# Four key tiles at once, and the norm weight carried in each row of x

## What was changed

All four key tiles are carried through the slices together, and the second pass is gone. The first number of each row of `x_keys` is the norm weight of that row, so ScalarE and VectorE read it from the same tile as x; the transfer of `norms` is issued later, from ScalarE's queue. The split of weights follows a list in which value slices 0 and 1 stand between key slices 5, 6 and 7; a value slice waits for the key products of its slice. The warm-up goes from 10 to 19 calls.

```diff
-SPLIT = (W_K, W_VV)
...
-        x_raw = [sb(f"x_raw{i}", [P, TK], F32, s_x) for i in range(4)]
+        x_gain = [sb(f"x_raw{i}", [P, 1 + TK], F32, s_x) for i in range(4)]
...
+        x_raw = [t[:, 1:1 + TK] for t in x_gain]
...
-            sp.dma_start(gains[:, :, :], norms).then_inc(id_in, 16)
...
-            for n in range(len(SPLIT) * KT):
-                p, k = SPLIT[n // KT], n % KT
+            for p, k in SPLITS:
                 if p == W_K:
                     pool.wait_ge(kw_in[k], 16)
+                elif k == KT - 1:
+                    pool.wait_ge(k1_ps, PAIRS)
                 else:
                     if k == 0:
                         pool.wait_ge(*panel_in(p))
...
-            act.wait_ge(id_in, 16)
             for k in range(KT):
+                gain = x_gain[k % len(x_raw)][:, 0:1]
                 act.wait_ge(x_in[k], 16)
...
-                    A(x_hi[:, k, :], x_raw[k % len(x_raw)][:, :], ACT.Copy, scale=g_pre[:, k:k + 1]).then_inc(xhi_made, 1)
+                    A(x_hi[:, k, :], x_raw[k % len(x_raw)][:, :], ACT.Copy, scale=gain).then_inc(xhi_made, 1)
...
+            act.dma_start(gains[:, :, :], norms).then_inc(id_in, 16)
...
+                if k in (5, 6):
+                    weights_left(W_VV, k - 5)
 
             rs2 = rs_key[:, 0:NKEY].rearrange("p (a b) -> p a b", a=2)
+            for k in range(2, KT - 1):
+                weights_left(W_VV, k)
             dve.wait_ge(k1_ps, 2)
             V.tensor_copy(*key_tile(1)).then_inc(k_raw, 1)
-            for k in range(4):
-                weights_left(KT + k)
             dve.wait_ge(rs_made, 1)
+            dve.wait_ge(k1_ps, 3)
             V.tensor_tensor(*key_tile(2), rs2, ALU.mult).then_inc(k_left, 1)
-            weights_left(KT + 4)
+            weights_left(W_VV, KT - 1)
+            dve.wait_ge(k1_ps, PAIRS)
+            V.tensor_tensor(*key_tile(3), rs2, ALU.mult).then_inc(k_left, 1)
...
             for k in range(1, KT - 1):
                 pe.wait_ge(xhi_made, k + 2)
-                pe.wait_ge(whi_made, k + 1)
-                for ct in range(3):
+                pe.wait_ge(whi_made, split_upto(W_K, k))
+                for ct in range(PAIRS):
                     key_products(ct, k, 0)
...
-            for ct in range(3):
+            for ct in range(PAIRS):
                 for n in range(3):
                     t = key_products(ct, KT - 1, n)
                 t.then_inc(k1_ps, 1)
-            for k in range(KT):
-                for n in range(3):
-                    t = key_products(3, k, n)
-                t.then_inc(kw_used, 1)
-                for c in ((0, 1), (2,))[k - 1] if 1 <= k < 3 else ():
+                for c in ((), (0, 1), (2,), ())[ct]:
...
-                    pe.wait_ge(k_left, 1 if n < 6 else PAIRS)
+                    pe.wait_ge(k_left, n // 2 - 1)
...
-WARM_START, WARM_NORM = 10, 10
+WARM_START, WARM_NORM = 19, 10
...
+SPLITS = [(W_K, k) for k in range(6)] + [(W_VV, 0), (W_K, 6), (W_VV, 1), (W_K, 7)] + [(W_VV, k) for k in range(2, KT)]
+
+
+def split_upto(p, k):
+
+    return SPLITS.index((p, k)) + 1
```

More of the change, by code:

```diff
@@ L98, in dram @@
         return nc.dram_tensor(name, shape, dt, kind=kind).ap()
-    x_keys = dram("x_keys", [KT, P, TK])
+    x_keys = dram("x_keys", [KT, P, 1 + TK])
     x_before = dram("x_before", [P, D])
@@ L316, in _ @@
                 if k:
-                    sp.dma_start(x_raw[k % len(x_raw)][:, :], x_keys[k]).then_inc(x_in[k], 16)
+                    sp.dma_start(x_gain[k % len(x_raw)][:, :], x_keys[k]).then_inc(x_in[k], 16)
                 sp.dma_start(kw[:, k, :], w_key[k]).then_inc(kw_in[k], 16)
                 if k == 0:
-                    sp.dma_start(x_raw[0][:, HALF:TK], x_keys[0, :, HALF:TK]).then_inc(x_late, 16)
+                    sp.dma_start(x_raw[0][:, HALF:TK], x_keys[0, :, 1 + HALF:1 + TK]).then_inc(x_late, 16)
             for p in (W_VV, W_SG, W_Q, W_U, W_A, *range(W_G, NPANEL)):
@@ L454, in _ @@
             act.preload_act_table_set("natural_log_exp_and_others")
-            act.dma_start(x_raw[0][:, 0:HALF], x_keys[0, :, 0:HALF]).then_inc(x_in[0], 16)
-            act.wait_ge(id_in, 16)
+            act.dma_start(x_gain[0][:, 0:1 + HALF], x_keys[0, :, 0:1 + HALF]).then_inc(x_in[0], 16)
             for k in range(KT):
+                gain = x_gain[k % len(x_raw)][:, 0:1]
                 act.wait_ge(x_in[k], 16)
                 if k == 0:
-                    A(x_hi[:, 0, 0:HALF], x_raw[0][:, 0:HALF], ACT.Copy, scale=g_pre[:, 0:1]).then_inc(xhi_made, 1)
+                    A(x_hi[:, 0, 0:HALF], x_raw[0][:, 0:HALF], ACT.Copy, scale=gain).then_inc(xhi_made, 1)
                     act.wait_ge(x_late, 16)
-                    A(x_hi[:, 0, HALF:TK], x_raw[0][:, HALF:TK], ACT.Copy, scale=g_pre[:, 0:1]).then_inc(xhi_made, 1)
+                    A(x_hi[:, 0, HALF:TK], x_raw[0][:, HALF:TK], ACT.Copy, scale=gain).then_inc(xhi_made, 1)
                 else:
-                    A(x_hi[:, k, :], x_raw[k % len(x_raw)][:, :], ACT.Copy, scale=g_pre[:, k:k + 1]).then_inc(xhi_made, 1)
+                    A(x_hi[:, k, :], x_raw[k % len(x_raw)][:, :], ACT.Copy, scale=gain).then_inc(xhi_made, 1)
                 if k > len(x_sq):
@@ L550, in _ @@
                 A(t, t, ACT.Sigmoid).then_inc(sig_made, 1)
-            act.dma_start(x_str[:, :, :], x_keys.rearrange("k p t -> p k t")[:, :, H0:H0 + NQ]).then_inc(stream_in, 16)
+            act.dma_start(x_str[:, :, :], x_keys.rearrange("k p t -> p k t")[:, :, 1 + H0:1 + H0 + NQ]).then_inc(stream_in, 16)
             act.preload_act_table_set("natural_log_exp_and_others")
@@ L596, in _, with weights_left @@
             V = nc.vector
[L597 to L602, removed]
+            def weights_left(p, k):
+                dve.wait_ge(whi_made, split_upto(p, k))
+                V.tensor_tensor(w_lo[:, k, :], panel(p, KT)[:, k, :], w_hi[:, k, :].bitcast(F32), ALU.subtract
                                 ).then_inc(wlo_made, 1)
@@ L607, in _ @@
                     dve.wait_ge(xhi_made, k + (2 if part.stop == TK else 1))
-                    V.scalar_tensor_tensor(x_lo[:, k, part], x_raw[k % len(x_raw)][:, part], g_pre[:, k:k + 1],
+                    V.scalar_tensor_tensor(x_lo[:, k, part], x_raw[k % len(x_raw)][:, part], x_gain[k % len(x_raw)][:, 0:1],
                                            x_hi[:, k, part].bitcast(F32), ALU.mult, ALU.subtract).then_inc(xlo_made, 1)
                     if part.start == 0:
-                        weights_left(k)
+                        weights_left(W_K, k)
                 dve.wait_ge(sq_made, k + 1)
@@ L630, in _ @@
                 V.tensor_tensor(dst, dst, rs2, ALU.mult).then_inc(k_left, 1)
[L631 to L634, removed]
             dve.wait_ge(masks, 1)
@@ L666, in _ @@
             dve.wait_ge(before_ps, 1)
+            dve.wait_ge(id_in, 16)
             V.tensor_tensor(h[:, :, NAP + 1:NH], bank(0)[:, 0:KT * BT * HALO].rearrange("p (k c) -> p k c", k=KT),
@@ L884, in _ @@
                 pe.wait_ge(xhi_made, c + 1)
-                for ct in range(3):
+                for ct in range(PAIRS):
                     key_products(ct, 0, 0, (c,))
                 pe.wait_ge(xlo_made, c + 1)
-                for ct in range(3):
+                for ct in range(PAIRS):
                     key_products(ct, 0, 1, (c,))
                 pe.wait_ge(wlo_made, 1)
-                for ct in range(3):
-                    key_products(ct, 0, 2, (c,))
+                for ct in range(PAIRS):
+                    t = key_products(ct, 0, 2, (c,))
+            t.then_inc(kw_used, 1)
             for k in range(1, KT - 1):
                 pe.wait_ge(xhi_made, k + 2)
-                pe.wait_ge(whi_made, k + 1)
-                for ct in range(3):
+                pe.wait_ge(whi_made, split_upto(W_K, k))
+                for ct in range(PAIRS):
                     key_products(ct, k, 0)
                 pe.wait_ge(xlo_made, k + 2)
-                for ct in range(3):
+                for ct in range(PAIRS):
                     key_products(ct, k, 1)
-                pe.wait_ge(wlo_made, k + 1)
-                for ct in range(3):
-                    key_products(ct, k, 2)
+                pe.wait_ge(wlo_made, split_upto(W_K, k))
+                for ct in range(PAIRS):
+                    t = key_products(ct, k, 2)
+                t.then_inc(kw_used, 1)
             pe.wait_ge(xlo_made, KT + 1)
-            pe.wait_ge(wlo_made, KT)
-            for ct in range(3):
+            pe.wait_ge(wlo_made, split_upto(W_K, KT - 1))
+            for ct in range(PAIRS):
                 for n in range(3):
@@ L927, in _ @@
                 elif n > NCH:
-                    pe.wait_ge(k_left, 1 if n < 6 else PAIRS)
+                    pe.wait_ge(k_left, n // 2 - 1)
                 for k in range(KT):
                     if n == 0:
-                        pe.wait_ge(wlo_made, KT + k + 1)
+                        pe.wait_ge(wlo_made, split_upto(W_VV, k))
```

(2 more changed lines are left out.)

## The computation

```python
h = rms_norm(x, g_mix_pre)
a, u, v, q, k, vv, gates = jnp.split(h @ w_in, IN_SPLITS, axis=-1)
...
g = jax.nn.sigmoid(gates.reshape(B, T, N_BRANCH, D_MODEL))
mixed = jnp.sum(g * br, axis=2) @ w_out
x = x + rms_norm(mixed, g_mix_post)
f, conv_state = conv_ffn(rms_norm(x, g_ffn_pre), conv_prefix, w_up, conv_w, conv_b, w_down)
x = x + rms_norm(f, g_ffn_post)
```

## Baseline

| what | value |
|---|---|
| time, median of 3 runs | 391.65 us (390.76 to 391.93) |
| profiled execution, its time and its span | 389.61 us, 387.9 us |
| spans of the eight cores | 385.9 to 387.9 us |
| mean granted TensorE clock | 0.997 to 0.998 of full |
| busy share of PE, DVE, ACT, POOL | 97%, 50%, 31%, 15% |
| L1158, PE, products of 128x128 by 128x131, f32 | 704 in 80.2 us |

### One profiled run, no edit

How to read it: one execution, slowest core, us unless ns; L and a number is a source line. 1 busy time by engine, 2 the same in 40 slices (tenths; PEclk the granted TensorE clock), 3 DMA queues, 4 the chain that set the end, 5 groups by cost and what they waited for, 6 DMA issues and landing times.

```text
span 387.9 us, 6867 instructions; the slowest of 8 cores (385.9 to 387.9 us)
## 1 busy us (share of the span) xinstructions
PE 377.7 (97%) x2886; PEld 347.1 (89%) x2886; DVE 195.5 (50%) x429; ACT 121.6 (31%) x227; POOL 59.6 (15%) x102
## 2 busy tenths in 40 slices
PE   7999999999999999999999999999999999999993
PEld 6888788888799998988899999989999999999992
DVE  2894289900118568778675534231755556530003
ACT  3760211011123344534563540025433223330000
POOL 4240151000131111135521000013000000000000
PEclk9999999999999999999999999999999999999999
DMA  5789310580272319999666399995988986668801
GB/s 178 279 326 305 122 57 27 166 269 0 91 266 81 138 29 321 320 174 235 236 216 218 91 180 271 323 331 179 290 294 291 286 302 210 244 202 303 292 2 55
DMA packets 11758, 79.50 MB, mean 205 GB/s; under 512 B 2592, under 2 KB 3744, under 8 KB 7248
## 3 DMA queue, kind: packets, MB, share of 16 engines
q1 hardware_dynamic: 7776, 74.74, 58.8%
q10 hardware_dynamic: 3296, 2.56, 3.7%
q0 software_dynamic: 656, 1.76, 1.2%
HBM read 77.82 MB, written 1.24 MB: 204 GB/s over the span
## 4 chain that ended last, share of the span: by engine, by line
PE 77%; issue 13%; POOL 3%; DVE 2%; ACT 1%; DMA 1%; SPq 0%; POOLq 0%; DVEq 0%; ACTq 0%
PE ps L1158 21%; PE ps L949 14%; PE ps L878 12%; PE ps L933 12%; PE ps L1174 10%; PE ps L1140 4%; POOL soft_hi L421 2%; DMA ring<-w_key 1%; PE ps L1048 1%; PE ps L1020 1%; PE ps L1038 1%; DVE sub L798 1%; PE ps L946 0%; PE ps L920 0%; PE ps L940 0%
## 5 line engine op out<-in xcount | busy, mean ns | idle before, releaser
L1158 PE MATMUL ps<-h,ring 128*128 128x131 f32 x704 | 80.2, 275 | 0.3 <-ACT h L568 0.3
L1158 PEld LDWEIGHTS ps<-h,ring 128*128 128x128 f32 x704 | 79.8, 189 | 0.7 <-issue 0.5
L949 PE MATMUL ps<-h,ring 128*128 128x131 f32 (+2 forms) x640 | 79.8, 280 | 0.0
L949 PEld LDWEIGHTS ps<-h,ring 128*128 128x128 f32 x640 | 74.7, 189 | 4.7 <-issue 3.0
L1174 PE MATMUL ps<-g_t,ring 128*128 128x129 f32 x352 | 39.5, 274 | 0.0
L1174 PEld LDWEIGHTS ps<-g_t,ring 128*128 128x128 f32 x352 | 39.4, 191 | 0.0
L580 ACT ACTIVATE conv<-up_x,conv_p 128x131 f32<-128x131 f32 x44 | 19.5, 489 | 47.9 <-DVE up_x L829 47.9
L839 DVE SCALAR_TENSOR_TENSOR conv<-up_x,conv_p,conv 128x131 f32<-128x131 f32 x88 | 27.4, 353 | 13.9 <-ACT conv L580 13.2
L421 POOL TENSOR_SCALAR soft_hi<-soft 128x520 fp32r<-128x520 f32 x16 | 15.0, 937 | 80.0 <-DVE soft L751 80.0
L523 ACT ACTIVATE soft<-zb 128x520 f32<-128x520 f32 x16 | 10.2, 638 | 51.8 <-DVE zb L711 51.8
L933 PE MATMUL ps<-w_lo,x_hi 128*128 128x512 f32 x64 | 25.3, 396 | 0.0
(11 more groups left out here) (178 smaller groups left out, 531.9 us busy)
## 6 DMA issues: line engine op xcount, KB each, us to landing
ring<-w_in SPq DMA_DIRECT2D x11, 2048.0 KB, 15.3
ring<-w_up SPq DMA_DIRECT2D x11, 2048.0 KB, 9.6
ring<-w_dn SPq DMA_DIRECT2D x8, 1408.0 KB, 7.7
ring<-w_br SPq DMA_DIRECT2D x3, 2048.0 KB, 9.1
ring<-w_out SPq DMA_DIRECT2D x2, 2048.0 KB, 12.6
x_raw<-x_keys SPq DMA_DIRECT2D x7, 513.0 KB, 9.3
ring<-w_key SPq DMA_DIRECT2D x8, 256.0 KB, 9.8
x_str<-x_keys ACTq DMA_DIRECT2D x1, 524.0 KB, 13.8
```

Source lines behind the costliest of these rows:

```text
L949: t = M(out, w[:, k, ct * P:(ct + 1) * P], x[:, k, cols], start=(k == 0), stop=(k == count - 1))
L1158: t = M(tiles(UP_BANKS[n % 4], 2, NQ)[:, i, :], panel(p, KT)[:, k, (2 * (n % 2) + i) * P:(2 * (n % 2) + i + 1) * P], h2[:, k, :], start=(k ...
```

## Measured

The edit saved 0.52% of the run time.

The changed kernel took 389.79 us (median of 8 runs, lowest 389.15) against 392.12 us for the kernel before beside it (lowest 390.71). Without the one slow run on either side (439.56 and 440.88 us), the ratio is 0.9948, with a 95% interval of 0.9931 to 0.9965, about 2.0 us; the two medians differ by 2.3 us. The spread shrank too: the other runs of the changed kernel lie between 389.15 and 390.09 us, those of the kernel before between 390.71 and 393.45 us.

What follows compares the result with a forecast made beforehand. TensorE was taken as the bound, busy 97% of the span; with values starting at 55.0 or 54.2 instead of 55.23 us, a gain of 0.2 to 1.0 us, it predicted 391.1 us, range 389.9 to 392.5.

Steps and rivals of the forecast that it cites:

- fixed price of 46.5 us: Key products up to the first value product: 44.43 + 2.1 = 46.5 us at full pace; no key product added or removed.
- doubles its pace on the way and ends at 8.46 us: Warm-up before the key products: 38 instructions end at 8.46 us on core 6, so values start at 55.0, not 55.23 us.
- the pace would double after 26 instructions: Warm-up: 0.232 us each at first, then 12 at 0.114 us; doubling after 19 would start the values at 54.2 us.
- the key slice which waits behind the value panel just fits: Key slice 6: the value panel lands at the latest at 40.9 us, and the slice starts at 42 us.
- A gain of 0.2 to 1.0 us: Whole kernel: values start at 55.0 or 54.2 us instead of 55.23 us, so 0.2 to 1.0 us gained.
- the likeliest case, a change within 0.3%: Whole kernel: time within 0.3% of before, chance 0.63, against 0.25 for faster and 0.12 for slower.
- 1.7 us of half pace behind 1.3 us of wait: Start of the key products on core 6 before: about 1.7 us lost to slow TensorE, 1.3 us to the wait.
- inputs don't bind with four tiles: Key stage: four tiles need a slice every 5.6 instead of 4.2 us, so inputs don't hold TensorE up.
- work back to back in the kernel before: Between the first key product and the value products, TensorE always has work; it is busy for 97% of the span.
- the norm transfer costs its 0.43 us of issue: Start of the kernel: moving the 16 KB transfer out of the first weights' way saves 0.43 us of issue.

## Looking back

### Why the prediction had the mechanism right and the size wrong

The main cause of the gain is time that TensorE no longer loses around the first key products: the gap ahead of them, and the half pace of the first of them. With the short warm-up (20 instructions) TensorE idled until the first slice was ready, for 0.9 to 2.2 us in the two traces of the kernel before and for up to 3.1 us in its variants, and on 17 of 40 core traces several of the first products ran at about 0.43 us instead of 0.23; with the long one (38 instructions), on none of 48. The length of the gap does not decide the pace: in the first trace of the kernel before, one core idled 2.09 us and began at full pace, another idled 0.93 us and ran eight products at half pace. With only the warm-up made longer, the kernel took 410.28 and 410.29 us, against 412.0 us for the kernel before on the chip of the experiments, where the whole change took 410.79 us. So the longer warm-up is enough by itself for all of the gain there. It isn't the only way: the whole change with the short warm-up took 410.85 us, for the carried norm weight brings the first products forward and so shortens the same gap. In the measurement that gave the 0.52% the parts weren't timed one by one.

- That the key stage has a fixed price of 46.5 us from its first product at full pace, so that only its start and its pace count: right. The changed kernel needed 46.6 us (8.08 to 54.71 us on core 6).
- That the warm-up doubles its pace on the way and ends at 8.46 us, with the values at 55.0 us on core 6: right, it ended at 8.32 us, and the values started at 54.71 us. That the pace would double after 26 instructions stood on no row; the warm-up of the eight cores took 6.1 to 7.5 us, so most doubled sooner.
- That the key slice which waits behind the value panel just fits: right. The panel landed some 8 us before TensorE came to that slice, and TensorE didn't wait.
- "A gain of 0.2 to 1.0 us": wrong, 2.0 us were measured, and 389.79 us lies just under the range of 389.9 to 392.5 us; the likeliest case, a change within 0.3%, didn't come. The mis-sized term is what the slowest core lost before. It was read from one execution, as 1.7 us of half pace behind 1.3 us of wait. That execution took 389.61 us, against a median of 391.65, which stood in the table of before: a usual execution takes some 2 us more, and the forecast set the gain of the short execution against the time of the usual one. A second trace of the kernel before shows a wait of 2.21 us and values at 56.10 us; with the four tiles alone (short warm-up, norm weights by their own transfer) a core waited 3.08 us and started its values at 56.84 us; with the carried weight alone one waited 3.10 us, ran 14 products slowly, and started them at 57.48 us. After the change no core at full clock was later than 54.91 us. An estimate for the slowest core of a usual execution of before, from its median of 392.1 us: 1.7 us lie between span and time, TensorE takes 326.4 us from the values to its last product, and the end behind that took 6.0 to 7.3 us in the two traces, so its values start at 56.7 to 58.0 us. That fits such cores; no usual execution of that measurement was traced.
- That inputs don't bind with four tiles: right, no core waited for a later slice in any trace. But the prediction also took TensorE to have work back to back in the kernel before, and with three tiles that can fail: with the warm-up alone TensorE waited 2.17 us for the second slice on one core, and 0.1 to 1.1 us on three more. Four tiles, which take 5.6 instead of 4.2 us a slice, take this loss away. At most it is a second, smaller cause: in the two traces of the kernel before itself the longest such wait was 0.14 us, and alone the tiles gave 0.9 us of 412, little more than the 0.65 us by which two sets of runs of the unchanged kernel differed, so their share is not shown.
- That the norm transfer costs its 0.43 us of issue: beside the long warm-up not even that (the changed kernel took 410.74 us with the transfer put back). Beside the short warm-up it counts for more: in the changed kernel with 10 calls the first product came at 5.6 to 7.1 us, where the kernel before began at 6.6 to 7.9 us; the gap shrank, and 1.2 us of the gain stayed. So the three parts overlap: each shortens, bridges or outlives the same lateness of the first slices, and their single gains (1.7 us for the warm-up, 0.9 for the tiles and 1.0 for the carried weight) don't add up.

Left open is how the 2.0 us divide between gap, half pace and late slices, and whether a warm-up between 10 and 19 calls would be better beside the carried weight: there the first product came at 5.6 to 7.1 us, while the long warm-up holds it back until 7.1 to 8.3 us. That wasn't tried.

### What to carry to other kernels

When the metric is the slowest of several cores, a loss that strikes now one core, now another is paid in nearly every execution: in each of the five traces with the short warm-up two to five of eight cores lost their pace. Look at the first microseconds of all cores, not of one. Before forecasting from a trace, hold its own time against the median: if it is shorter than the usual execution by more than the gain in question, the trace lacks what the change may remove. Dummy products that run until the first data land are worth their cost if the wait varies, for they keep the pace up and cost only the cores that would have been early.

### What the runs showed of the hardware

TensorE's pace can fall after work has begun again. In the second trace of the kernel before, core 3 idled for 2.21 us, began at full pace (0.26 us a product for six), and then fell to a granted clock of 0.50, 1.2 GHz, until about 12.7 us. With the tiles alone a core that had idled 3.08 us was at 0.50 between 9 and 11 us, and at 1.00 from 13 us, while it worked without a break.

The Trainium skill, page "TensorE: Matmul & The Clock Gate", section "Part 1: The HAM clock gate", says that "the default state is throttled, and activity releases the throttle". The traces agree: 20 warm-up instructions took 4.64 us on most cores, all slow, and 38, at that pace 8.8 us, took 5.9 to 7.5 us. It also says that the number of slow matmuls of one kernel differs from run to run. The traces agree there too: core 0 of the kernel before ran eight products at half pace in the first trace and none in the second.

The granted clock of the record doesn't show every slow product. In the second trace of the kernel before, core 1 began at 7.06 us with products of 0.47 and 0.43 us, and the record has 1.00 for the whole stretch:

```profile
7.00:9.00 2.00, 1.94 (x5) 1.00 0.97 294
```

So the start of a kernel is better read from the distance between starts in the timeline.
